# Output tiles of a four-way token mixer in three parts instead of two, and the finishing of a recurrence's tiles spread over three chunks

## The chip, the cores and the metric

The kernel runs on one core of one Trainium2 chip. Its TensorE (matmuls, weight loads, transposes), VectorE, ScalarE, GpSimd (POOL) and SyncE (which only issues loads) run programs of their own and wait for one another on semaphores. The metric is the device time of one execution in microseconds; the time given is the median of the runs.

## The reference, cut to what matters

The program is two blocks over 512 tokens of 1024 features, in float32: two hybrid layers of attention and retention, then a feed-forward, a token mixer and a second feed-forward. Only the mixer's end is touched:

```
o_r = rwkv7_scan(r_h, split_heads(decay), k_h, v_h, kk, split_heads(a))
mu = jnp.mean(o_r, axis=-1, keepdims=True)
var = jnp.mean(jnp.square(o_r - mu), axis=-1, keepdims=True)
gn = ((o_r - mu) * lax.rsqrt(var + RWKV_GN_EPS)).reshape(B, T, G) * rwkv_ln_w + rwkv_ln_b
bonus = (jnp.sum(r_h * k_h * split_heads(rwkv_r_k), axis=-1, keepdims=True) * v_h).reshape(B, T, G)
y_rwkv = (gn + bonus) * g_r
...
y = jnp.concatenate([y_pool, y_hgrn, y_rwkv, y_gla], axis=-1).astype(u.dtype)
return y @ w_out
```

Four mixers give 256 features each. Three of them (pool, hgrn, gla) are finished when the fourth, the RWKV-7 recurrence with a state per head, still has its chunks to run. Then all 1024 features are multiplied by `w_out` and added to x.

## The kernel before

All data is feature-major, 128 partitions by 512 tokens a tile, but the recurrence works token-major. A product in float32 is made of three passes over rounded operands: high by high, high by low, low by high (`three_passes`, trace lines L468 to L470). A weight unit is loaded by SyncE into one of four raw slots (L2624), ScalarE rounds it to its high part (`w_high`, L1944 through the helper line L1924), VectorE subtracts to get the low part (`w_low`, L1177); three such pairs of slots exist. `use()` on VectorE and ScalarE splits the unit two ahead of the one now used. SyncE asks for unit n once unit n - 4 is split.

The stretch of the change is `recurrence`. It has eight chunks of 64 tokens (c = 0 to 7); two chunks make a tile of 128 tokens (t = c // 2). In each chunk:

- TensorE waits for the state S of this chunk, makes "carried" from it (L1097) and the state's part of the tile's output (L1103, called the state's read here). VectorE adds W1 to carried, which gives U (L1864).
- For all but the last chunk TensorE makes the "S step" from U (L1112); VectorE turns it into the next S with an addition and a multiplication by the fade (L1868, L1871), which ScalarE made ahead (L2446).
- After an odd chunk TensorE adds the tile's own products (L1121, L1125, called the tile's output here); ScalarE copies it to SBUF. `finish_tile` then works on it: VectorE takes mean and variance (its first step), ScalarE the root, VectorE scales, gates and adds (its second step, "gating"), TensorE turns it to feature-major (`finish_tile` of TensorE, L1155), ScalarE and VectorE write its high and low part (`y_high`, `y_low`, the third step).

Beside this, TensorE has a filler: the output product of the six finished feature tiles (pool, hgrn, gla) for each of eight output tiles, 6 x 3 = 18 matmuls of 512 columns each, 144 in all. The generator `output_parts` hands it out in parts; every engine has a generator of that name and calls `next(filler)` at the same two places of a chunk: between carried and the S step, and at the chunk's end. What is left after chunk 7 is done in a row; then tile 3 is turned, and the last products (`mix last`) add the recurrence's two feature tiles to each output tile.

Each engine does its instructions in the order of its program, so that order, written by hand, decides who waits. Before the change TensorE's filler has two parts of nine matmuls a tile:

```
if k == 2:
    yield
```

and the second call of a chunk is left out in chunks 2, 4 and 6 (`ONE_PART`, L51, L1131). The turning of tile t - 1 stands right behind the output of tile t:

```
if t:
    finish_tile(m, t - 1)
```

VectorE does a tile's first step after the S of the even chunk that follows (L1872), and its second and third after the S of the odd chunk (L1874).

In the trace most lines are those of helpers: `group` (L450) for carried and the S step, `transposes` (L456), `act` (L1924), `tt` (L1177), `ts` (L1181), `reduce` (L1193). So go by the operands: `sb_kI,sb_W2T` is carried, `sb_kI,sb_rE` the state's read, `sb_tokB,sb_tokA` and `sb_kkE,sb_tokB` the S step, `sb_M_rk` and `sb_M_rb` the tile's output, `sb_shared,sb_y_rwkv` the turning, `sb_y_high,sb_w_high` and its like the filler. S, S1 and the fades lie in `sb_kI`, U in `sb_kkE`, the recurrence's tiles in `sb_y_rwkv`, the eight output tiles are added to `sb_x`.

Of the kernel before, what the change touches and what calls it, by code (L numbers as in the profile page):

```python
# [11 lines left out]
ALU = mybir.AluOpType  # L12
# [6 lines left out]
KT = D // P  # L19
TT = SEQ // P  # L20
# [29 lines left out]

ONE_PART = (2, 4, 6)  # L51

# [376 lines left out]
def tensor_engine(e, s, mem, units):  # L429
# [633 lines left out]
    def recurrence(m):  # L1063
# [8 lines left out]
        def output_parts():  # L1072
            for f in range(KT):
                i = take(("mix out", f), ("mix added", f))
                held.add(i)
                n, high, low = next_unit()
                for k in range(6):
                    p.wait_ge(*of(*y_signal[k]))
                    last = three_passes(banks[i][:, :], (high[:, blk(k)], low[:, blk(k)]),
                                        (m.y_high[:, k, :], m.y_low[:, k, :]), k == 0, k == 5)  # L1080
                    if k == 2:
                        yield
                last.then_inc(*p.up("weights used", n))
                p.mark("mix out", f)
                held.discard(i)
                yield
# [3 lines left out]
        for c in range(n_chunks):  # L1090
# [14 lines left out]
            made.then_inc(*p.up("S read", c))  # L1105
            next(filler, None)
            if c < n_chunks - 1:
# [6 lines left out]
            if c % 2 == 1:  # L1114
# [13 lines left out]
                held.discard(o)  # L1128
                if t:
                    finish_tile(m, t - 1)  # L1130
            if c not in ONE_PART:  # L1131
                next(filler, None)
        for _ in filler:
# [32 lines left out]
def vector_engine(e, s, mem, units):  # L1166
# [5 lines left out]
    def bank(*key):  # L1172
        return mem.banks[s.bank[key]]
# [641 lines left out]
    def recurrence(m):  # L1815
# [7 lines left out]
        for k, (name, f) in enumerate((name, f) for name in ("hgrn", "gla") for f in range(2)):  # L1823
            v.wait_ge(*of("y high", name, f))
            stt(m.y_low[:, 2 + k, :], bank("turned y", name, f)[:, :], mem.col(name + "_norm", f), m.y_high[:, 2 + k, :],
                ALU.mult, ALU.subtract, "y low", name, f)

        def output_parts():
            for f in range(KT):
                use()  # L1830
                yield
                v.wait_ge(*of("mix out", f))
                tt(x[:, f, :], x[:, f, :], bank("mix out", f)[:, :], ALU.add, "mix added", f)
                yield

        def finish_tile(t):
# [20 lines left out]

        filler, finishing = output_parts(), iter(())
        n_chunks = SEQ // CHUNK
        for c in range(n_chunks):  # L1860
            t, r = c // 2, slice(64 * (c % 2), 64 * (c % 2) + 64)
            if c:
                v.wait_ge(*of("carried", c))
                tt(m.U[r, t, :], bank("carried", c)[r, 0:G], m.W1[r, t, :], ALU.add, "U", c)  # L1864
            next(filler, None)
            if c < n_chunks - 1:
                v.wait_ge(*of("S step", c))
                tt(m.S1, tiles(bank("S step", c)[:, 0:G]), m.S, ALU.add, *STEP)  # L1868
                v.wait_ge(*of("faded", c))
                v.wait_ge(*of("S read", c))  # L1870
                tt(m.S, m.S1, m.fades[c % 2], ALU.mult, "S", c + 1)  # L1871
            next(finishing, None)  # L1872
            if c % 2 == 1:
                for _ in finishing:  # L1874
                    pass
                finishing = finish_tile(t)
                if c == n_chunks - 1:
                    next(finishing)
                    next(finishing)
            if c not in ONE_PART:  # L1880
                next(filler, None)
        for _ in filler:
            pass
        for _ in finishing:
            pass
        for f in range(KT):
# [25 lines left out]
def scalar_engine(e, s, mem, units, t):  # L1912
# [499 lines left out]
    def recurrence(m):  # L2412
# [9 lines left out]
        def output_parts():  # L2422
            for f in range(KT):
                use()
                yield
                yield

        def finish_tile(i):
            var = small[:, 132 + 8 * i:136 + 8 * i]
            a.wait_ge(*of("rwkv var", i))  # L2430
            act(var, var, "rwkv root", i, func=ACT.Sqrt, scale=1.0 / 64, bias=GN_EPS)
            yield
            yield
            part = (slice(None), slice(6, 8), blk(i))
            a.wait_ge(*of("turned y", "rwkv", i))
            act(m.y_high[part], tiles(bank("turned y", "rwkv", i)[:, 0:G]), "y high", "rwkv", i)
            yield

        filler, finishing = output_parts(), iter(())
        n_chunks = SEQ // CHUNK  # L2440
        for c in range(n_chunks):
            if c < n_chunks - 1:
                if c >= 2:
                    a.wait_ge(*of("S", c - 1))
                for f in range(2):
                    act(m.fades[c % 2][:, f, :], mem.table("same_head"), "faded", c,  # L2446
                        scale=m.eB[:, f, 64 * c + 63:64 * c + 64])
            next(filler, None)
            next(finishing, None)
            if c % 2 == 1:  # L2450
                i = c // 2
                a.wait_ge(*of("rwkv out", i))
                act(m.y_tok["rwkv"][:, i, :], bank("rwkv out", i)[:, 0:G], "rwkv out landed", i)
                for _ in finishing:
                    pass
                finishing = finish_tile(i)
                if c == n_chunks - 1:
                    next(finishing)
                    next(finishing)
            if c not in ONE_PART:  # L2460
                next(filler, None)
        for _ in filler:
            pass
        for _ in finishing:
            pass
        for f in range(KT):
# [305 lines left out]
```

## Time and profile before

| what | us or share |
|---|---|
| median of 3 runs (1722.51 to 1725.03) | 1723.39 |
| the profiled execution, its own time | 1722.58 |
| its span, from the first to the last instruction | 1720.8 |
| TensorE busy | 96% |
| VectorE busy | 50% |
| ScalarE busy | 39% |
| mean granted clock of TensorE | 0.982 |
| the recurrence's stretch, from chunk 0 to the start of the last products | 1253.58 to 1325.74 |

The table is read so: a busy TensorE is the rule, and the shares are means over stages with different limits. The mean granted clock says how far TensorE ran at its full 2.4 GHz; at 0.50 it runs at 1.2 GHz. The other times are counted from the span's start.

### The profile page before, as it was taken

Reading aid. Unit: us, or ns where it says so; the run is one execution under the profiler, and the core shown is the slowest. Engines: PE = TensorE matmul, PEld = TensorE weight load, DVE = VectorE, ACT = ScalarE, POOL = GpSimd, SP = SyncE. Lnnn points to the kernel's source line nnn. Section 1 sums busy time; section 2 is a strip of 40 time slices with the busy share of each in tenths; the row PEclk is TensorE's granted clock in tenths of the full one; section 3 lists DMA queues with packets and bytes.
Section 4 is the critical chain, followed back from the end, with each engine's and each line's share of the span. In section 5 each row is a group of like instructions: output and inputs, shape, how many; then the busy total and the mean of one; then the engine's idle time right before and its main releaser. Section 6 shows DMA issues by size and latency. Waiting matters only on the chain.

```text
span 1720.8 us, 23811 instructions
## 1 busy us (share of the span) xinstructions
PE 1653.3 (96%) x9528; PEld 1339.7 (78%) x9528; DVE 862.6 (50%) x1169; ACT 668.9 (39%) x1017; POOL 119.0 (7%) x126
## 2 busy tenths in 40 slices
PE   7999999999999999999999999999988899999997
PEld 6777778877777778888888877877866688888886
DVE  5633445552444745544433578577546454444333
ACT  6144564314665433333323455346323333333221
POOL 0001001000100200000000400001410100000000
PEclk9999999999999999999999999998989999999998
DMA  5412212331222223333333422210011132333331
GB/s 180 147 50 86 86 50 86 110 123 61 87 62 74 74 86 98 98 98 98 89 89 105 138 74 70 60 62 1 4 44 62 51 110 96 98 98 92 101 97 54
DMA packets 40751, 144.15 MB, mean 84 GB/s; under 512 B 4816, under 2 KB 4832, under 8 KB 40256
## 3 DMA queue, kind: packets, MB, share of 16 engines
q1 hardware_dynamic: 37008, 130.87, 24.2%
q0 software_dynamic: 2192, 8.87, 1.7%
q10 hardware_dynamic: 1440, 2.88, 0.5%
q8 instruction: 76, 1.25, 0.3%
q14 instruction: 35, 0.29, 0.0%
HBM read 140.50 MB, written 2.10 MB: 83 GB/s over the span
## 4 chain that ended last, share of the span: by engine, by line
PE 79%; DVE 12%; ACT 5%; issue 1%; POOL 1%; DMA 1%; ACTq 0%; DVEq 0%; POOLq 0%
PE bank L468 23%; PE bank L469 22%; PE bank L470 22%; PE bank L450 3%; DVE sb_w_low L1177 2%; PE bank L965 2%; PE bank L456 2%; DVE sb_E L1177 1%; ACT sb_w_high L1924 1%; PE bank L686 1%; PE bank L665 1%; PE bank L622 1%; DVE sb_xg_low L1185 1%; DVE sb_x L1177 1%; DVE sb_rot L1177 1%
## 5 line engine op out<-in xcount | busy, mean ns | idle before, releaser
L1177 DVE TENSOR_TENSOR sb_w_low<-sb_raw,sb_w_high 128x1024 fp32r<-128x1024 f32 (+1 forms) x253 | 309.3, 1223 | 388.6 <-ACT sb_w_high L1924 382.8
L468 PE MATMUL bank<-sb_xg_high,sb_w_high 128*128 128x512 f32 x1176 | 468.9, 399 | 24.0 <-DVE sb_xg_low L1185 15.2
L470 PE MATMUL bank<-sb_xg_high,sb_w_low 128*128 128x512 f32 x1176 | 461.3, 392 | 0.0
L469 PE MATMUL bank<-sb_xg_low,sb_w_high 128*128 128x512 f32 x1176 | 461.2, 392 | 0.0
L1924 ACT ACTIVATE sb_w_high<-sb_raw 128x1024 fp32r<-128x1024 f32 (+1 forms) x253 | 263.2, 1040 | 358.2 <-PE bank L470 327.9
L468 PEld LDWEIGHTS bank<-sb_xg_high,sb_w_high 128*128 128x128 f32 x1176 | 222.8, 189 | 90.4 <-issue 31.9
L470 PEld LDWEIGHTS bank<-sb_xg_high,sb_w_low 128*128 128x128 f32 x1176 | 222.7, 189 | 47.7
L469 PEld LDWEIGHTS bank<-sb_xg_low,sb_w_high 128*128 128x128 f32 x1176 | 223.0, 190 | 44.5
L470 PE MATMUL bank<-sb_h_high,sb_w_low 128*128 128x512 f32 x352 | 136.9, 389 | 0.0
L469 PE MATMUL bank<-sb_h_low,sb_w_high 128*128 128x512 f32 x352 | 136.9, 389 | 0.0
L468 PE MATMUL bank<-sb_h_high,sb_w_high 128*128 128x512 f32 x352 | 136.9, 389 | 0.0
L2501 POOL TENSOR_TENSOR sb_square_sum<-sb_square_sum,sb_square 128x512 f32<-128x512 f32 x34 | 44.7, 1314 | 959.1 <-ACT sb_square L1924 883.6
L468 PE MATMUL bank<-sb_w_high,sb_xg_high 128*128 128x512 f32 x256 | 102.8, 402 | 0.2 <-DVE sb_w_low L1177 0.2
L469 PE MATMUL bank<-sb_w_low,sb_xg_high 128*128 128x512 f32 x256 | 99.9, 390 | 0.0
L470 PE MATMUL bank<-sb_w_high,sb_xg_low 128*128 128x512 f32 x256 | 99.7, 390 | 0.0
L468 PEld LDWEIGHTS bank<-sb_h_high,sb_w_high 128*128 128x128 f32 x352 | 66.1, 188 | 13.8
L469 PEld LDWEIGHTS bank<-sb_h_low,sb_w_high 128*128 128x128 f32 x352 | 66.1, 188 | 13.7
L470 PEld LDWEIGHTS bank<-sb_h_high,sb_w_low 128*128 128x128 f32 x352 | 66.1, 188 | 13.7
L1924 ACT ACTIVATE sb_h_high<-sb_up 128x512 fp32r<-128x512 f32 x44 | 27.8, 632 | 118.1 <-DVE sb_up L1177 118.1
L1177 DVE TENSOR_TENSOR sb_up<-bank,sb_inv_rms 128x512 f32<-128x512 f32 x44 | 30.4, 692 | 80.9 <-PE bank L470 80.2
L1924 ACT ACTIVATE sb_gate<-sb_gate 128x512 f32<-128x512 f32 x44 | 27.8, 632 | 94.8 <-DVE sb_gate L1177 94.8
L468 PEld LDWEIGHTS bank<-sb_w_high,sb_xg_high 128*128 128x128 f32 x256 | 48.0, 188 | 17.9 <-issue 7.4
(338 smaller groups left out, 1966.9 us busy)
## 6 DMA issues: line engine op xcount, KB each, us to landing
sb_raw<-w_ffn_in SPq DMA_DIRECT2D x88, 512.0 KB, 3.5
sb_raw<-w_ffn_out SPq DMA_DIRECT2D x32, 512.0 KB, 3.5
sb_raw<-w_tok SPq DMA_DIRECT2D x24, 512.0 KB, 3.9
sb_raw<-w_mix_f SPq DMA_DIRECT2D x18, 512.0 KB, 3.6
sb_raw<-w_rot SPq DMA_DIRECT2D x16, 512.0 KB, 3.7
sb_raw<-w_qk SPq DMA_DIRECT2D x16, 512.0 KB, 3.5
sb_raw<-w_out SPq DMA_DIRECT2D x16, 512.0 KB, 3.4
sb_raw<-w_ffn_out SPq DMA_DIRECT2D x16, 384.0 KB, 3.2
```

Of the source, the lines that this page charges most:

```text
L450: made = e.matmul(out, lhsT, rhs, start=n == 0, stop=n == len(pairs) - 1)
L456: made = e.transpose(banks[i][:, blk(n)], in_, mem.ident)
L468: e.matmul(out, w[0], v[0], start=first, stop=False)
L469: e.matmul(out, w[0], v[1], start=False, stop=False)
L470: return e.matmul(out, w[1], v[0], start=False, stop=last)
L622: made = e.matmul(out[k], m.feat["rk"][r, f, blk(j)], m.feat["rq"][r, f, j * P:], start=part == 0, stop=part == 1)
L665: e.matmul(out[k], m.qT[r, j, blk(q)], m.kT[r, j, 0:keys], start=True, stop=True).then_inc(*p.up("scores", n, 2 * j + k, q))
L686: made = e.matmul(out[64 * k:64 * k + 64, blk(q)], m.tok["av"][:, key, h * ATT_DIM:(h + 1) * ATT_DIM], m.probT[:, 2 * (q % 2) + k, blk(key ...
L965: made = e.matmul(out(banks[i], t, c), left(t, c), right(t, c), start=True, stop=True)
L1177: e.tensor_tensor(out, a, b, op).then_inc(*v.up(*signal))
L1924: e.activation(out, in_, func, bias=bias, scale=scale, accum_out=accum).then_inc(*a.up(*signal))
L2501: e.tensor_tensor(out, a, b, op).then_inc(*g.up(*signal))
```

## The change

TensorE's filler has three parts a tile, of six matmuls each, and both calls of every chunk are kept, so that two parts are made in each chunk. The turning of tile 0 moves to chunk 4 and that of tile 1 to chunk 6, both between the state's read and the first part; tile 2 is turned after the loop, and tile 3 at the very end as before. On VectorE a finished tile t has its variance step in the chunk after its output, its gating in the chunk after that, and its low part in the third; ScalarE's root and high part are moved to match. VectorE adds an output tile to x at the call after the one in which TensorE ends it, and its splits stand at the middle call of a tile.

```diff
@@ tensor_engine, output_parts
-                    if k == 2:
+                    if k in (1, 3):
                         yield
@@ tensor_engine, recurrence
             made.then_inc(*p.up("S read", c))
-            next(filler, None)
+            if c in (4, 6):
+                finish_tile(m, c // 2 - 2)
+            next(filler)
...
                 held.discard(o)
-                if t:
-                    finish_tile(m, t - 1)
-            if c not in ONE_PART:
-                next(filler, None)
+            next(filler)
+        finish_tile(m, TT - 2)
         for _ in filler:
             pass
         finish_tile(m, TT - 1)
@@ vector_engine, recurrence
+        def add_output(f):
+            v.wait_ge(*of("mix out", f))
+            tt(x[:, f, :], x[:, f, :], bank("mix out", f)[:, :], ALU.add, "mix added", f)
+
         def output_parts():
             for f in range(KT):
+                if f:
+                    add_output(f - 1)
+                yield
                 use()
                 yield
-                v.wait_ge(*of("mix out", f))
-                tt(x[:, f, :], x[:, f, :], bank("mix out", f)[:, :], ALU.add, "mix added", f)
-                yield
+                yield
+            add_output(KT - 1)
...
-        filler, finishing = output_parts(), iter(())
+        filler, finishing = output_parts(), [finish_tile(i) for i in range(TT)]
...
-            next(finishing, None)
-            if c % 2 == 1:
-                for _ in finishing:
-                    pass
-                finishing = finish_tile(t)
-                if c == n_chunks - 1:
-                    next(finishing)
-                    next(finishing)
-            if c not in ONE_PART:
-                next(filler, None)
+
+            if c % 2 == 0:
+                if t >= 1:
+                    next(finishing[t - 1])
+                if t >= 2:
+                    next(finishing[t - 2])
+            elif t >= 1:
+                next(finishing[t - 1])
+            next(filler)
+        next(finishing[TT - 1])
+        next(finishing[TT - 2])
+        next(finishing[TT - 1])
         for _ in filler:
             pass
-        for _ in finishing:
-            pass
+        next(finishing[TT - 1])
@@ scalar_engine, recurrence
         def output_parts():
             for f in range(KT):
+                yield
                 use()
                 yield
                 yield
...
-            next(filler, None)
-            next(finishing, None)
+            next(filler)
+            i = c // 2
             if c % 2 == 1:
-                i = c // 2
                 a.wait_ge(*of("rwkv out", i))
                 act(m.y_tok["rwkv"][:, i, :], bank("rwkv out", i)[:, 0:G], "rwkv out landed", i)
-                for _ in finishing:
-                    pass
-                finishing = finish_tile(i)
-                if c == n_chunks - 1:
-                    next(finishing)
-                    next(finishing)
-            if c not in ONE_PART:
-                next(filler, None)
+            else:
+                if i >= 2:
+                    tile_high(i - 2)
+                if i >= 1:
+                    tile_root(i - 1)
+            next(filler)
+        tile_high(TT - 2)
+        tile_root(TT - 1)
         for _ in filler:
             pass
-        for _ in finishing:
-            pass
+        tile_high(TT - 1)
```

## Rows read from the trace of the kernel before

**Rows 1.** The page's busy table: busy time, share of the span, instructions.

```profile
PE 1653.3 (96%) x9528; PEld 1339.7 (78%) x9528; DVE 862.6 (50%) x1169; ACT 668.9 (39%) x1017; POOL 119.0 (7%) x126
```

**Rows 2.** TensorE's waits, 1253.5 to 1326: total, times, longest, in us.

```profile
PE bank L456 <- DVE sb_y_rwkv L1177: 5.7, 3, 2.5
...
PE bank L450 <- DVE sb_kI L1177: 3.2, 3, 1.1
```

**Rows 3.** Windows of 1 us: five engines' busy times, granted clock, DMA share, GB/s.

```profile
1283.00:1284.00 1.00, 1.00 (x5) 0.81 (x4) 0.30 (x1) 0.60 (x2) 0.00 (x0) 0.50 0.00 0
...
1300.00:1301.00 1.00, 0.66 (x3) 0.69 (x4) 0.20 (x1) 0.00 (x0) 0.00 (x0) 0.51 0.24 94
...
1315.00:1316.00 1.00, 0.40 (x3) 0.43 (x4) 0.42 (x1) 0.00 (x0) 0.00 (x0) 1.00 0.00 0
```

**Rows 4.** Timeline, 1280 to 1316: start, duration, engine, operation, idle time before it.

```profile
1280.53 0.43 DVE L1177 TENSOR_TENSOR sb_kI<-sb_kI 128x256 f32<-128x256 f32 x1
...
1282.76 0.48 PE L456 MATMUL bank<-sb_shared,sb_y_rwkv 128*128 128x128 f32 x2 [1.75 <-DVE sb_y_rwkv L1177]
...
1286.76 0.65 PE L450 MATMUL bank<-sb_kI,sb_W2T 128*64 128x128 f32 x4
...
1300.34 0.66 PE L456 MATMUL bank<-sb_shared,sb_y_rwkv 128*128 128x128 f32 x2 [2.51 <-DVE sb_y_rwkv L1177]
...
1304.20 0.65 PE L450 MATMUL bank<-sb_kI,sb_W2T 128*64 128x128 f32 x4
...
1315.61 0.41 PE L456 MATMUL bank<-sb_shared,sb_y_rwkv 128*128 128x128 f32 x2 [1.45 <-DVE sb_y_rwkv L1177]
```

**Rows 5.** Timeline of chunk 1 on TensorE, 1262 to 1268.

```profile
1262.25 0.65 PE L450 MATMUL bank<-sb_kI,sb_W2T 128*64 128x128 f32 x4
...
1263.27 0.50 PE L468 MATMUL bank<-sb_y_high,sb_w_high 128*128 128x512 f32 x1
...
1265.53 0.48 PE L450 MATMUL bank<-sb_tokB,sb_tokA 64*128 64x128 f32 x2
...
1266.62 0.33 PE L1121 MATMUL bank<-sb_tokB,sb_M_rk 64*64 64x64 f32 x4
...
1267.69 0.50 PE L468 MATMUL bank<-sb_y_high,sb_w_high 128*128 128x512 f32 x1
```

**Rows 6.** Timeline of the tail on TensorE, 1317 to 1326.

```profile
1317.93 0.39 PE L468 MATMUL bank<-sb_y_high,sb_w_high 128*128 128x512 f32 x1
...
1324.05 0.38 PE L456 MATMUL bank<-sb_shared,sb_y_rwkv 128*128 128x128 f32 x2
...
1325.74 0.47 PE L468 MATMUL bank<-sb_y_high,sb_w_high 128*128 128x512 f32 x1 [1.31 <-DVE sb_y_low L1177]
```

**Rows 7.** Timeline from chunk 2's S step to chunk 3's U.

```profile
1273.24 0.49 PE L450 MATMUL bank<-sb_tokB,sb_tokA 64*128 64x128 f32 x2
...
1275.47 0.65 PE L450 MATMUL bank<-sb_kI,sb_W2T 128*64 128x128 f32 x4 [1.07 <-DVE sb_kI L1177]
...
1277.55 0.20 ACT L1924 ACTIVATE sb_small<-sb_small 128x4 f32<-128x4 f32 x1 [6.59 <-DVE sb_small L1193]
1277.62 0.43 DVE L1177 TENSOR_TENSOR sb_kkE<-bank,sb_W 64x256 f32<-64x256 f32 x1
```

**Rows 8.** Groups by form, 1253.5 to 1325.7: count, busy us, mean ns, idle before.

```profile
L1177 DVE TENSOR_TENSOR sb_w_low<-sb_raw,sb_w_high 128x768 fp32r<-128x768 f32 x6 | 5.7, 958 | 2.7 <-ACT sb_w_high L1924 2.4
L1924 ACT ACTIVATE sb_kI<-sb_mixer,sb_eB 128x128 f32<-128x128 f32 x14 | 5.6, 402 | 0.8
L1177 DVE TENSOR_TENSOR sb_x<-sb_x,bank 128x512 f32<-128x512 f32 x8 | 5.5, 687 | 10.1 <-PE bank L470 9.9
...
L1924 ACT ACTIVATE sb_w_high<-sb_raw 128x768 fp32r<-128x768 f32 x6 | 5.1, 844 | 5.7 <-PE bank L470 5.4
...
L1177 DVE TENSOR_TENSOR sb_y_low<-bank,sb_y_high 128x256 fp32r<-128x256 f32 x4 | 1.7, 424 | 3.5 <-ACT sb_y_high L1924 3.4
```

**Rows 9.** DMA issues, 1250 to 1330: size, median us from issue to landing.

```profile
sb_raw<-w_mix_out_rwkv SPq DMA_DIRECT2D x2, 512.0 KB, 3.6
```

More of the change, by code:

```diff
@@ L49 @@
 ATT_STEPS = [(j, q) for j in range(ATT_HEADS // 2) for q in range(TT)]
-ONE_PART = (2, 4, 6)
 OUT_PIECES = ((0, 2), (2, 4), (4, 6), (6, 7), (7, 8))
@@ L2426, in output_parts, with tile_root @@
                 yield
-        def finish_tile(i):
+        def tile_root(i):
             var = small[:, 132 + 8 * i:136 + 8 * i]
@@ L2431, in finish_tile, with tile_high @@
             act(var, var, "rwkv root", i, func=ACT.Sqrt, scale=1.0 / 64, bias=GN_EPS)
-            yield
-            yield
+        def tile_high(i):
             part = (slice(None), slice(6, 8), blk(i))
@@ L2436, in finish_tile @@
             act(m.y_high[part], tiles(bank("turned y", "rwkv", i)[:, 0:G]), "y high", "rwkv", i)
-            yield
-        filler, finishing = output_parts(), iter(())
+        filler = output_parts()
         n_chunks = SEQ // CHUNK
@@ L2447, in recurrence @@
                         scale=m.eB[:, f, 64 * c + 63:64 * c + 64])
-            next(filler, None)
-            next(finishing, None)
+            next(filler)
+            i = c // 2
             if c % 2 == 1:
-                i = c // 2
                 a.wait_ge(*of("rwkv out", i))
                 act(m.y_tok["rwkv"][:, i, :], bank("rwkv out", i)[:, 0:G], "rwkv out landed", i)
-                for _ in finishing:
-                    pass
-                finishing = finish_tile(i)
-                if c == n_chunks - 1:
-                    next(finishing)
-                    next(finishing)
-            if c not in ONE_PART:
-                next(filler, None)
+            else:
[3 more added lines that the diff above has]
+                    tile_root(i - 1)
+            next(filler)
+        tile_high(TT - 2)
+        tile_root(TT - 1)
         for _ in filler:
             pass
-        for _ in finishing:
-            pass
+        tile_high(TT - 1)
         for f in range(KT):
```

## The prediction

> **What bounds the kernel now.** I read the page's busy table first: TensorE is busy for 96% of the span [rows 1], so the change can only win where TensorE is idle or slowly clocked. The diff touches the recurrence of the mixers alone; the waits of TensorE in that stretch (1253.5 to 1326 us) show what is to be had there: 5.7 us in three waits of the turning of a tile for its gating (L1155), and 3.2 us in three waits of "carried" for the new state S (L1096) [rows 2]. Next the windows: the granted clock is 0.50 at 1283 us and 0.51 at 1300 us, that is 1.2 GHz, and 1.00 (2.4 GHz) at 1315 us [rows 3]. The turnings just before those stretches had idled 1.75, 2.51 and 1.45 us [rows 4]: the two longer waits were followed by the lower clock, the shortest not. Last the timeline, chunk by chunk, for what a step costs.
>
> From chunk 1 [rows 5]: carried and the state's read take 1.02 us (1262.25 to 1263.27), nine filler matmuls 2.26 (to 1265.53), the S step 1.09 (to 1266.62), the tile's output 1.07 (to 1267.69). In a long row the filler goes faster: 27 matmuls from 1317.93 to 1324.05 are 6.12 us, 0.227 each [rows 6]. So nine would be 2.04, and each interruption of the filler costs 0.22; a part of six is then 6 x 0.227 + 0.22 = 1.58 us.
>
> **What the change removes.** (a) The S waits. S is ready 2.23 us after the S step's start (1273.24 to 1275.47) [rows 7]. Chunks 2, 4 and 6 now issue no filler between an S step and the next carried, so TensorE waits about 1.08 three times. After the change a part stands there: 1.09 + 1.58 = 2.67 is over 2.23, and the 3.2 us go. In odd chunks the tile's output lies there as well.
>
> (b) The waits for gating. Now tile t's turning is queued right behind tile t+1's output. VectorE starts the gating only after S (1280.53 + 0.43 = 1280.96), and the turning that waits for it starts at 1282.76 [rows 4], 1.8 later. After the change the turning of tile 0 stands in chunk 4 and that of tile 1 in chunk 6, behind a part (1.58) and carried (1.02), one chunk after the gating. With a = the S step's start in chunk 3, gating is ready at a + 2.23 + 1.8 = 4.03, and TensorE comes to the turning at 1.09 + 1.07 + 1.58 + 1.02 = 4.76: covered by 0.7. Tile 2's turning comes after the loop's last part: an output and a part (2.65) against 1.8 for the gating behind U, covered by 0.8. The 5.7 us go.
>
> (c) The slow clock behind two of those waits. Turning and nine matmuls took 4.00 us (1282.76 to 1286.76) and 3.86 (1300.34 to 1304.20) [rows 4], against 2.26 for the nine at full clock and about 0.2 for two transposes: 1.5 and 1.4, together 2.9 us.
>
> **What it adds.** (d) Interruptions. The same 144 filler matmuls stand in 13 rows before (2, 2, 1, 2, 1, 2, 1, 2 by chunk, the last joined to the tail) and in 16 plus a tail after: 4 x 0.22 = 0.9 us.
>
> (e) Waits for U. VectorE works in order, and U of an odd chunk stands behind what the even chunk does after S. There the cover shrinks from nine matmuls to six: with a now the S step's start in the even chunk, TensorE wants U at a + 1.09 + 1.58 + 1.02 + 1.58 = 5.27.
> - Chunk 3: only the first step of tile 0 precedes U, as before the change, when U began 2.15 us after carried (1277.62, 1275.47) [rows 7]. U is ready at a + 2.23 + 2.15 + 0.43 + 0.05 = 4.86: no wait, with 0.4 to spare.
> - Chunk 5: behind it now also tile 0's y_low (0.42) and the third output tile's addition (0.69) [rows 8], with gaps of about 0.1 each: 4.86 + 0.52 + 0.79 = 6.17. A wait of 0.9 us.
> - Chunk 7: before U stand tile 2's first step, tile 1's y_low, and the split of the seventh output unit, which waits for ScalarE's high part. ScalarE reaches that only after the root, which ends 2.28 us after S (1277.55 + 0.20 - 1275.47) [rows 7]. Then 0.84 for the high part, 0.96 for the low part [rows 8], U 0.43 and about 0.28 of gaps: 2.23 + 2.28 + 0.84 + 0.96 + 0.43 + 0.28 = 7.02. A wait of 1.75 us; the tile's output (L1117) and the last part stand behind it.
>
> These 2.65 us are bounded below by nothing (if the shorter queue's gaps vanish and parts run longer) and above by the same with the clock falling at both (rival 1). I take 2.65, since every term has a row of the same shape.
>
> **Moved at no cost.** The additions (eight) and splits keep their number. Weights: a unit's split (unit f+2 at call 3f+2 of the filler, used from call 3f+7) precedes its first use by five calls, some 10 us; the split takes 0.84 + 0.96. SP's loads are released by these splits; the last two output units, of 3.6 us each [rows 9], are asked for in chunks 3 and 5 and used 20 us or more later, and the first of the feed-forward follows in chunk 7, still over 10 us ahead; without that cover a late unit would cost up to 3.6. POOL has nothing until the squares. On ScalarE the next chunk's fade (two of 0.4 [rows 8]) stands behind the root; it ends some 3.3 us after S, and S needs it 5 us after. PSUM: an output tile holds its bank for a chunk and a half; of eight banks at most two are held, and the tightest reuse, the S step of chunk 5 in the bank of the third output tile, waits for an addition that precedes the U it needs anyway. In the tail 48 matmuls (10.9 us) instead of 27 stand ahead of tile 3's turning; VectorE has there tile 3's two steps (2.1 + 1.6), three splits (0.96 for 768 columns and, scaled by that, 1.3 for each of two with 1024), two additions (1.6) and a y_low (0.5), 9.4 in all, with the gating first: still covered. The last wait, from turning (1324.05) to the first last product (1325.74) [rows 6], stays.
>
> **Sum.** 3.2 + 5.7 + 2.9 - 0.9 - 2.65 = 8.25 us. The profiled execution of before took 1722.58 us (span 1720.8); with the gain 1714.3. The median of the runs is 0.8 above it, so the forecast is 1723.39 - 8.25 = 1715.1 us.
>
> **Rivals.**
> 1. The clock falls behind the new waits. Chunk 7's 1.75 us equals the wait that was followed by 1.2 GHz, and is over the 1.45 that was not [rows 4]. For it: behind it comes only the tile's output, 64-column matmuls. Against: six full matmuls stand ahead of it, where before it was the tile's output that preceded the idle time, and the waits of 1.08 kept the clock. Price 1.5 from (c): 6.75 us of gain, 1716.6; at chunk 5 too, 5.3 and 1718.1. The Trainium skill's Perfetto Trace Analysis, Matmul Optimizations, says that this engine's power follows its use, so matmuls should run back to back in batches; by that rule alone shorter batches with waits speak against this change, and it would give 1718.1. The trace agrees only for the two longest waits.
> 2. The new waits don't come: then the gain is 8.25 + 2.65 = 10.9 and the time 1712.5. Against it: VectorE's order is fixed and each term is measured.
> 3. The change doesn't do what it says, since TensorE's idle time only changes place: a turning or a split turns up late in two or three chunks, at 1.5 to 2.5 each, as today [rows 2]. With 5.7 us back, 2.5 are left: 1720.9, no difference. Against it are the covers of 0.7 and 0.8 in (b).
> 4. Slower: VectorE becomes the ring. Over a pair of chunks it has two U (0.9), two S (2.0), 2.1 + 1.6 + 0.5 for tiles and about 2.4 for splits and additions, 9.5 us, against 2 x (1.02 + 3.16 + 1.09) + 1.07 = 11.6 on TensorE. To end 3.4 us slower, the three pairs from chunk 2 on would have to lose 11.7 us more, 3.9 each beyond the 2.65 counted: VectorE would have to stand waiting, in its order, 6 us of each pair. A wait of ScalarE's high part behind the root is the only such place, and comes once. Price: 1727 or more.
>
> **Numbers.** Forecast 0.50; rival 1 0.32; rival 2 0.06; rival 3 0.07; rival 4 0.05. 0.2% (3.4 us) is about what a measurement of this kernel can tell from no change. Faster: 0.50 + 0.32 + 0.06 = 0.88; same 0.07; slower 0.05. The range goes from rival 2 (1712.5) to rival 1 at both places (1718.1), a little wider for the runs' spread: 1712.4 to 1718.4.
>
> **What would show it.** TensorE's waits at L1096 for S and at L1155 for gating gone; a wait of about 0.9 us at the S step of chunk 5 and of 1.75 at the tile's output of chunk 7, both for U (L1864); clock 1.00 from chunk 1 to the end; 16 rows of six filler matmuls at 1.58; the last products starting 8 us earlier against the recurrence's start. Wrong if the turnings still wait, if chunk 3 waits for U, or if the clock falls where no wait of 1.75 stands.

## The result and the profile after

The changed kernel takes 1713.44 us (median of 4 runs, 1711.98 to 1715.15) beside 1723.02 us (4 runs, 1722.51 to 1725.03) for the kernel before: a ratio of 0.9948, interval 0.9931 to 0.9965, that is 9.6 us less (6.0 to 11.9). The forecast was 1715.1 us, 8.25 less. The profiled execution took 1714.84 us, with a span of 1713.0.

Line numbers have moved: carried and the S step are L449 (L450 before), the turning L455 (L456), the filler's matmuls L467 to L469, the state's read L1102, the tile's output L1122 and L1126, VectorE's two-input operations L1176, ScalarE's L1930.

The page's busy table of the changed kernel: busy time, share of the span, instructions.

```profile
PE 1654.2 (97%) x9528; PEld 1339.7 (78%) x9528; DVE 862.6 (50%) x1169; ACT 669.0 (39%) x1017; POOL 118.8 (7%) x126
```

The counts are those of [rows 1] and the work is the same: what went is idle time. TensorE's waits in the recurrence of the changed kernel, from 1253.5 to 1326 us:

```profile
PE bank L1102 <- DVE sb_kI L1201: 4.8, 1, 4.8
PE bank L1122 <- DVE sb_kkE L1176: 1.7, 1, 1.7
PE bank L467 <- DVE sb_y_low L1176: 1.2, 1, 1.2
PE bank L449 <- DVE sb_kkE L1176: 0.9, 1, 0.9
```

Both groups of [rows 2] are gone: no turning waits for the gated tile and no carried for S. Two waits are new, both for U (sb_kkE on VectorE): 0.9 us at the S step of chunk 5 and 1.7 at the tile's output of chunk 7. The first and third stood in the kernel before too: 4.8 ahead of chunk 0, and the last product's y_low, 1.31 in [rows 6].

Next the timeline of the changed kernel, in order of time: a whole part of six matmuls ahead of an S step, the step from S step to carried that used to wait, then U and S step of chunks 3 and 5, the queue on VectorE ahead of U in chunk 7, and the four turnings.

```profile
1266.15 0.50 PE L467 MATMUL bank<-sb_y_high,sb_w_high 128*128 128x512 f32 x1
...
1267.72 0.48 PE L449 MATMUL bank<-sb_tokB,sb_tokA 64*128 64x128 f32 x2
...
1274.07 0.48 PE L449 MATMUL bank<-sb_tokB,sb_tokA 64*128 64x128 f32 x2
...
1276.74 0.65 PE L449 MATMUL bank<-sb_kI,sb_W2T 128*64 128x128 f32 x4
...
1278.45 0.43 DVE L1176 TENSOR_TENSOR sb_kkE<-bank,sb_W 64x256 f32<-64x256 f32 x1
...
1279.33 0.49 PE L449 MATMUL bank<-sb_tokB,sb_tokA 64*128 64x128 f32 x2
...
1284.10 0.44 PE L455 MATMUL bank<-sb_shared,sb_y_rwkv 128*128 128x128 f32 x2
...
1292.14 0.46 PE L449 MATMUL bank<-sb_tokB,sb_tokA 64*128 64x128 f32 x2 [0.91 <-DVE sb_kkE L1176]
...
1296.88 0.44 PE L455 MATMUL bank<-sb_shared,sb_y_rwkv 128*128 128x128 f32 x2
...
1302.95 0.20 ACT L1930 ACTIVATE sb_small<-sb_small 128x4 f32<-128x4 f32 x1 [5.21 <-DVE sb_small L1192]
...
1303.27 0.84 ACT L1930 ACTIVATE sb_w_high<-sb_raw 128x768 fp32r<-128x768 f32 x1
...
1304.14 0.96 DVE L1176 TENSOR_TENSOR sb_w_low<-sb_raw,sb_w_high 128x768 fp32r<-128x768 f32 x1 [0.70 <-ACT sb_w_high L1930]
1305.21 0.43 DVE L1176 TENSOR_TENSOR sb_kkE<-bank,sb_W 64x256 f32<-64x256 f32 x1
...
1305.69 0.33 PE L1122 MATMUL bank<-sb_tokB,sb_M_rk 64*64 64x64 f32 x4 [1.72 <-DVE sb_kkE L1176]
...
1308.25 0.38 PE L455 MATMUL bank<-sb_shared,sb_y_rwkv 128*128 128x128 f32 x2
...
1319.37 0.38 PE L455 MATMUL bank<-sb_shared,sb_y_rwkv 128*128 128x128 f32 x2
```

The reader is to see three things. A row without a bracket did not wait, and all four turnings are such rows. The part of six took 1.57 us (1266.15 to 1267.72), and S step to carried 2.67 (1274.07 to 1276.74). And in chunk 7 U ran in the order that the prediction gave it: root (1302.95), high part (1303.27), low part (1304.14), U (1305.21).

Last the windows of the changed kernel, with the granted clock behind the five engines' busy times: at the start of the recurrence, and at the wait of 1.72 us.

```profile
1260.00:1262.00 2.00, 2.00 (x9) 1.78 (x8) 1.17 (x2) 1.81 (x5) 0.00 (x0) 0.50 0.01 4
...
1264.00:1266.00 2.00, 2.00 (x11) 1.24 (x9) 0.55 (x2) 0.00 (x0) 0.00 (x0) 0.69 0.32 73
...
1304.00:1305.00 1.00, 0.00 (x0) 0.00 (x0) 0.86 (x1) 0.11 (x1) 0.00 (x0) 1.00 0.00 0
1305.00:1306.00 1.00, 0.31 (x10) 0.31 (x12) 0.76 (x4) 0.00 (x0) 0.00 (x0) 1.00 0.00 0
1306.00:1307.00 1.00, 1.00 (x31) 0.93 (x26) 0.93 (x3) 0.12 (x1) 0.00 (x0) 1.00 0.77 168
```

Behind the new wait the clock stays at 1.00 in this profile. At the start TensorE runs at 1.2 GHz (0.50) until 1265 us, 9 us from the state's read of chunk 0. In the kernel before, whose chunk 0 began at 1253.58, it was back at 1.00 within 6 us:

```profile
1260.00:1262.00 2.00, 2.00 (x10) 1.59 (x9) 0.98 (x3) 0.01 (x1) 0.00 (x0) 1.00 0.41 100
```

The first two parts of six therefore took 2.86 us each instead of 1.57 (1257.35 to 1260.21, and 1262.21 to 1265.07). The prediction has no term for this.

**Where the span's 7.8 us went** (1720.8 to 1713.0). The recurrence, from the state's read of chunk 0 to the start of the last products, took 64.63 us after (1256.31 to 1320.94) and 72.16 before (1253.58 to 1325.74, [rows 6]): 7.53 less. What comes ahead of it, in code that is the same, took 2.73 longer in this execution, and what follows 3.0 less.

### The profile page after: what moved, and what is told of

The parts are those of the page before. It is cut to its first block, busy times and chain, and to the rows that moved or that the text cites. A ratio compares the mean times of both kernels' runs of the same rounds, so it can differ in the third digit from the quotient of the medians.

```text
span 1713.0 us, 23811 instructions
## 1 busy us (share of the span) xinstructions
PE 1654.2 (97%) x9528; PEld 1339.7 (78%) x9528; DVE 862.6 (50%) x1169; ACT 669.0 (39%) x1017; POOL 118.8 (7%) x126
## 4 chain that ended last, share of the span: by engine, by line
PE 81%; DVE 11%; ACT 5%; issue 1%; POOL 1%; DMA 0%; ACTq 0%; DVEq 0%; POOLq 0%
PE bank L467 24%; PE bank L468 23%; PE bank L469 23%; PE bank L449 3%; DVE sb_w_low L1176 2%; PE bank L964 2%; PE bank L455 1%; PE bank L685 1%; ACT sb_w_high L1930 1%; PE bank L664 1%; PE bank L621 1%; DVE sb_E L1176 1%; DVE sb_xg_low L1184 1%; PE bank L809 1%; DVE sb_rot L1176 1%
## 5 line engine op out<-in xcount | busy, mean ns | idle before, releaser
L1176 DVE TENSOR_TENSOR sb_w_low<-sb_raw,sb_w_high 128x1024 fp32r<-128x1024 f32 (+1 forms) x253 | 311.2, 1230 | 386.7 <-ACT sb_w_high L1930 380.8
L467 PE MATMUL bank<-sb_xg_high,sb_w_high 128*128 128x512 f32 x1176 | 468.7, 399 | 22.7 <-DVE sb_xg_low L1184 14.2
L469 PE MATMUL bank<-sb_xg_high,sb_w_low 128*128 128x512 f32 x1176 | 461.5, 392 | 0.0
L1930 ACT ACTIVATE sb_w_high<-sb_raw 128x1024 fp32r<-128x1024 f32 (+1 forms) x253 | 263.2, 1040 | 354.5 <-PE bank L469 323.6
L467 PEld LDWEIGHTS bank<-sb_xg_high,sb_w_high 128*128 128x128 f32 x1176 | 222.6, 189 | 89.8 <-issue 32.0
L469 PEld LDWEIGHTS bank<-sb_xg_high,sb_w_low 128*128 128x128 f32 x1176 | 222.8, 189 | 47.4
L469 PE MATMUL bank<-sb_h_high,sb_w_low 128*128 128x512 f32 x352 | 136.9, 389 | 0.0
L467 PE MATMUL bank<-sb_h_high,sb_w_high 128*128 128x512 f32 x352 | 136.9, 389 | 0.0
L467 PE MATMUL bank<-sb_w_high,sb_xg_high 128*128 128x512 f32 x256 | 103.4, 404 | 0.2
L469 PE MATMUL bank<-sb_w_high,sb_xg_low 128*128 128x512 f32 x256 | 99.9, 390 | 0.0
L467 PEld LDWEIGHTS bank<-sb_h_high,sb_w_high 128*128 128x128 f32 x352 | 66.1, 188 | 13.8
L469 PEld LDWEIGHTS bank<-sb_h_high,sb_w_low 128*128 128x128 f32 x352 | 66.1, 188 | 13.8
L1930 ACT ACTIVATE sb_h_high<-sb_up 128x512 fp32r<-128x512 f32 x44 | 27.8, 632 | 118.1 <-DVE sb_up L1176 118.1
L1176 DVE TENSOR_TENSOR sb_up<-bank,sb_inv_rms 128x512 f32<-128x512 f32 x44 | 30.4, 692 | 80.8 <-PE bank L469 80.2
L1930 ACT ACTIVATE sb_gate<-sb_gate 128x512 f32<-128x512 f32 x44 | 27.8, 632 | 94.9 <-DVE sb_gate L1176 94.9
L467 PEld LDWEIGHTS bank<-sb_w_high,sb_xg_high 128*128 128x128 f32 x256 | 48.3, 189 | 18.0 <-issue 7.6
```

Of the source, the lines that this page charges most:

```text
L467: e.matmul(out, w[0], v[0], start=first, stop=False)
L469: return e.matmul(out, w[1], v[0], start=False, stop=last)
L1176: e.tensor_tensor(out, a, b, op).then_inc(*v.up(*signal))
L1930: e.activation(out, in_, func, bias=bias, scale=scale, accum_out=accum).then_inc(*a.up(*signal))
```

## The experiments

"Slow" below is the time at 1.2 GHz in the recurrence, read from the windows. Nearly half of it is lost: at the slow start of the changed kernel a filler matmul begins every 0.43 us, at full clock every 0.23. Comparisons are with the kernel before on the same chip. Three theories were to be told apart: that the gain is waits taken away less waits for U (the prediction); that the clock behind the waits decides (rival 1); and, once the start was seen to be slow, that what lies ahead of the recurrence matters as much. The expectations name one more, that the even filler is what pays.

**The change again, and its two parts alone.** after_again is the changed kernel once more. e1 keeps the old halves of an output tile and the old ONE_PART, and has only the turning spread over chunks. e2 is the kernel before with the three parts and both calls in each chunk, and no moved turning. e3 is the change with U first: on VectorE the second filler step of an even chunk stands behind the next chunk's U, and so does the y_low of a tile.

```
e1, against the changed kernel            e2, against the kernel before
-                    if k in (1, 3):      -                    if k == 2:
+                    if k == 2:           +                    if k in (1, 3):
                         yield                                     yield
...
-            next(filler)                 -            if c not in ONE_PART:
+            if c not in ONE_PART:        -                next(filler, None)
+                next(filler)             +            next(filler, None)
```

```
e3, VectorE, against the changed kernel
-            next(filler)
             if c < n_chunks - 1:
+                if c % 2:
+                    next(filler)
+                next(filler)
                 v.wait_ge(*of("S step", c))
...
-            if c % 2 == 0:
-                if t >= 1:
-                    next(finishing[t - 1])
+            if t >= 1:
+                next(finishing[t - 1])
+            if c % 2:
                 if t >= 2:
                     next(finishing[t - 2])
-            elif t >= 1:
-                next(finishing[t - 1])
-            next(filler)
+                if c == n_chunks - 1:
+                    next(filler)
+                    next(filler)
+                next(filler)
```

after_again, expected:

> The changed kernel once more, beside the variants. By the forecast's terms (3.2 us of S waits, 5.7 of turning waits and 2.9 of slow clock behind them removed; 0.9 of interruptions and 2.6 of new waits for U added) it is 8 to 9.5 us faster than before. In its profile: no wait of TensorE for S or for a turning, waits for U of 0.9 us in chunk 5 and 1.7 in chunk 7. The rival theory (the even filler, two equal parts in every chunk, is what pays) expects the same time here.

e1_turn_only, expected:

> Only the spreading of the tiles' finishing, with the old filler of two parts of nine and no second part in chunks 2, 4 and 6. By the forecast's terms the turning waits (5.7) and the slow clock behind them (2.9) go, the S waits (3.2 in three) stay, and no wait for U comes, since U stands only behind the first step and a low part and nine matmuls cover it: 8.6 us faster than before, 1714.4, as fast as the whole change within 1 us. The rival theory (the even filler is what pays) expects most of the gain to be missing: under 4 us faster, 1719 or more.

e2_parts_only, expected:

> Only the three parts a tile with two parts in each chunk; a tile's finishing and turning stand where they stood. By the forecast's terms the S waits (3.2) go, four interruptions (0.9) come, U waits 0.4 us in chunk 5 and 1.7 in chunk 7, and the turnings wait as before (5.7) with the slow clock behind them: within 0.5 us of before, 1722.8. The rival theory (the even filler is what pays) expects 4 us faster or more.

e3_u_first, expected:

> The whole change, but VectorE takes the low part of the tile before last and the even chunk's second piece of filler work (addition or split) only after the next chunk's U. By the forecast's terms both waits for U (0.9 and 1.7) go and nothing else moves: 2.6 us faster than the change, 10.9 faster than before, about 1712. If instead the waits for U are set by the first step alone, or what is put off comes due at the next S or turning, it stays within 1 us of the change.

Measured, five rounds each, with the profile's stretch of the recurrence:

| kernel | us | ratio to before, interval | recurrence, us | slow, us |
|---|---|---|---|---|
| after_again | 1713.23 | 0.9944 [0.9924, 0.9965] | 65.06 | 9.7 |
| e1_turn_only | 1713.3 | 0.9947 [0.9926, 0.9968] | 62.90 | 3.1 |
| e2_parts_only | 1720.26 | 0.9992 [0.9977, 1.0007] | 68.86 | 9.2 |
| e3_u_first | 1710.87 | 0.9933 [0.9913, 0.9953] | 60.14 | 3.3 |

TensorE's waits in the recurrence, first of e1:

```profile
PE bank L1104 <- DVE sb_kI L1204: 4.5, 1, 4.5
PE bank L451 <- DVE sb_kI L1179: 3.2, 3, 1.1
PE bank L469 <- DVE sb_y_low L1179: 1.9, 1, 1.9
```

of e2:

```profile
PE bank L455 <- DVE sb_y_rwkv L1175: 4.4, 3, 2.2
PE bank L1120 <- DVE sb_kkE L1175: 1.7, 1, 1.7
...
PE bank L449 <- DVE sb_kkE L1175: 0.4, 1, 0.4
```

and of e3:

```profile
PE bank L1102 <- DVE sb_kI L1201: 4.9, 1, 4.9
PE bank L467 <- DVE sb_y_low L1176: 1.2, 1, 1.2
PE bank L449 <- DVE sb_x L1176: 0.3, 1, 0.3
```

The spread turning alone (e1) takes the turnings' waits away, leaves S at 3.2, and is as fast as the whole change. The three parts alone (e2) take the S waits away, bring waits for U of 2.1 us, leave the turnings 4.4 us, and no difference from before can be measured. So the gain is the moved turning's, and that the even filler pays is ruled out. One part of e2's expectation missed: the turnings were to wait 5.7 us with the slow clock behind them, and they waited 4.4 with the clock at 1.00. In the change the parts win 3.2 on S and pay 2.63 for U and 0.3 to 0.85 in interruptions, next to nothing on balance. Where the waits for U are removed by order (e3), no wait for U or S of over 0.3 is left and the parts do pay. Against after_again that is 2.4 us by the medians; the two intervals overlap, so by time alone it isn't settled, but the waits that went add up to it.

e1 and e3 have nearly the same slow time, so they also give the price of interruptions: 62.90 - 60.14 = 2.76 = S waits 3.2 - 0.3 (the new one at L449) + 0.7 (the last wait, 1.88 in e1, 1.18 in e3) - d, which makes d 0.85. The change itself against e1 gives less. In after_look (64.13, shown below) the start is slow for 4.1 us, 1.0 more than in e1, and one fall of the clock costs 1.6. Without these, e1 is 0.8 longer = 3.2 + 0.7 - 2.64 (waits for U) - d, which makes d 0.45. By the other two profiles of the change it is 0.3 to 0.4. So d lies between 0.3 and 0.85.

**Halves with the spread turning, both calls a chunk (e4).** The changed kernel with the parts undone, but a half at every call.

```
-                    if k in (1, 3):
+                    if k == 2:
                         yield
```

> The whole change with two parts of nine a tile instead of three of six: all 144 filler matmuls are made inside the loop, none is left for the tail. By the forecast's terms the waits for U go (nine matmuls cover them, 2.6 us back), but tile 3's variance, gating and turning have no cover: an addition, 2.1, a low part and 1.7 us of VectorE between the last part and the turning, some 5 us of wait, and the clock may fall behind it (1.5 to 3 us in the last products). 2.5 to 5.5 us slower than the change, 4 to 7 faster than before. If the tail's cover is worth nothing, it is as fast as the change or 2.6 faster.

Measured: 1717.4 us, 0.9969 [0.9956, 0.9982]. By the ratios that is 4.0 us slower than the change, as expected. The eight tiles' 16 halves are used up in the 16 calls, and next to nothing is left for the tail: the last tile's turning waits for its gating, and the clock falls behind that wait. Timeline, then windows of e4:

```profile
1318.17 0.69 PE L455 MATMUL bank<-sb_shared,sb_y_rwkv 128*128 128x128 f32 x2 [4.85 <-DVE sb_y_rwkv L1176]
```

```profile
1316.00:1318.00 2.00, 0.00 (x0) 0.00 (x0) 1.76 (x5) 0.17 (x1) 0.00 (x0) 1.00 0.00 0
...
1320.00:1322.00 2.00, 2.00 (x5) 1.63 (x6) 1.23 (x1) 0.45 (x1) 0.00 (x0) 0.50 0.04 12
```

The three parts are therefore not only there for S: with 24 thirds for 16 calls eight are left for the tail, and these cover the last gating. Halves can leave a cover as well: e1 keeps 27 matmuls for the tail by leaving out three calls, its last turning does not wait, and it pays with the S waits.

**A longer wait for U (e5).** Four needless memsets on VectorE stand ahead of U in chunk 7, to lengthen the wait that rival 1 is about.

```
             if c:
+                if c == n_chunks - 1:
+                    for half in range(4):
+                        memset(mem.square[:, half % 2, :], 0.0, *STEP)
                 v.wait_ge(*of("carried", c))
```

> The whole change with four needless memsets of 512 columns on VectorE ahead of U in chunk 7, so that TensorE's 1.7 us wait there becomes some 3.8. If the length of a wait decides whether the clock falls (the first rival's mechanism), TensorE runs at 1.2 GHz for some 3 us behind it and the kernel loses 2.1 plus 1.5 us: 3.6 slower than the change. If not, it loses 2.1 us alone and the granted clock stays 1.00 there.

Measured, three rounds: 1720.96 us, 0.9983 [0.997, 0.9995]. The wait is 4.3 us, 2.6 more than in the changed kernel, and now the clock falls. Timeline of e5, then its windows:

```profile
1307.48 0.48 PE L1122 MATMUL bank<-sb_tokB,sb_M_rk 64*64 64x64 f32 x4 [4.33 <-DVE sb_kkE L1176]
...
1312.11 0.56 PE L455 MATMUL bank<-sb_shared,sb_y_rwkv 128*128 128x128 f32 x2
```

```profile
1306.00:1307.00 1.00, 0.00 (x0) 0.00 (x0) 0.72 (x2) 0.00 (x0) 0.00 (x0) 0.50 0.86 332
...
1311.00:1312.00 1.00, 1.00 (x4) 0.71 (x3) 0.91 (x3) 0.00 (x0) 0.00 (x0) 0.50 0.00 0
```

By the ratios to before the loss against the change is about 6.5 us: 0.9983 - 0.9946 = 0.0037 of 1723 (after and after_again taken together). That is more than the 3.6 that were expected. The trace shows 4.9 of it: the wait's 2.6, and a clock at 1.2 GHz until 1312.5, about 5 us behind the wait's end. From the wait's end to the turning it is 4.63 us, against 2.56 in the changed kernel (1305.69 to 1308.25), and the stretch from this turning to the last is 0.2 longer. That is 2.3 lost, more than the 1.5 of the price. The recurrence agrees: 69.87 us, against 65.06 in after_again, whose start was slow for as long (9.6 and 9.7). The 1.6 left over aren't assigned; the intervals are as wide as that.

**The same kernels once more (before_look1, before_look2, e2_look, after_look).** Does a wait of 1.7 to 2.5 us always bring the clock down? Unchanged kernels, one profile each.

before_look1, expected:

> The kernel before, profiled again: which waits for a turning does the clock fall behind? If a wait's length decides, the falls come again behind the waits of 1.75 and 2.5 us and not behind 1.45: 2.9 us in each profile, as the forecast's term has it. If the wait's place in time decides as well (the waits of 2.2 us in the variant with the parts only had full clock behind them), the falls come behind other waits from one profile to the next, or at some of them only.

before_look2, expected:

> As the look before: the same falls behind the same two waits if length alone decides, other ones if not. The waits themselves stay at 5.7 us for the turnings and 3.2 for S in either case.

e2_look, expected:

> The variant with the three parts alone, profiled again: waits for turnings of 4.4 us in three, the longest 2.2, as in its first profile. If length alone decides, the clock stays full behind them again; if place decides as well, a fall may come, and the stretch is then some 1.5 us longer for each.

after_look, expected:

> The changed kernel, profiled a third time: waits for U of 0.9 and 1.7 us and none for S or a turning. Two profiles had full clock behind the 1.7 us; by the first rival it falls in some executions, at 1.5 us each.

Measured: 1722.32, 1722.62, 1723.6 and 1712.32 us, beside 1723.12 for before. Not always. In before_look1 the first turning waits as long as in [rows 4], and the clock stays; behind the second it falls. Timeline of before_look1, then its windows:

```profile
1283.60 0.41 PE L456 MATMUL bank<-sb_shared,sb_y_rwkv 128*128 128x128 f32 x2 [1.75 <-DVE sb_y_rwkv L1177]
...
1286.01 0.65 PE L450 MATMUL bank<-sb_kI,sb_W2T 128*64 128x128 f32 x4
...
1299.58 0.41 PE L456 MATMUL bank<-sb_shared,sb_y_rwkv 128*128 128x128 f32 x2 [2.52 <-DVE sb_y_rwkv L1177]
```

```profile
1283.00:1285.00 2.00, 1.40 (x7) 1.22 (x8) 0.85 (x2) 0.84 (x2) 0.00 (x0) 1.00 0.00 0
...
1301.00:1303.00 2.00, 2.00 (x7) 1.52 (x5) 0.00 (x0) 0.34 (x1) 0.00 (x0) 0.50 0.03 8
```

This gives the price of a fall from the same rows of one kernel: the turning and its nine matmuls took 2.41 us here (1283.60 to 1286.01) and in [rows 4] 4.00 behind the first fall and 3.86 behind the second, so 1.6 and 1.45 are lost.

In after_look the wait for U in chunk 7 is the same 1.72 us as in the first profile of the changed kernel, and here the clock does fall, for 3.4 us. From that wait's end to the last turning it is 15.30 us (1299.14 to 1314.44), against 13.68 in the first profile (1305.69 to 1319.37): 1.6 lost again. Timeline of after_look, then its windows:

```profile
1299.14 0.33 PE L1122 MATMUL bank<-sb_tokB,sb_M_rk 64*64 64x64 f32 x4 [1.72 <-DVE sb_kkE L1176]
```

```profile
1300.00:1301.00 1.00, 1.00 (x12) 0.84 (x9) 0.86 (x3) 0.38 (x1) 0.00 (x0) 0.66 0.75 283
1301.00:1302.00 1.00, 1.00 (x3) 0.74 (x3) 0.90 (x2) 0.00 (x0) 0.00 (x0) 0.50 0.37 148
```

e2_look repeats e2: turnings that wait up to 2.24 us with no fall. All the profiles together, for waits of over 1.4 us inside the recurrence (the wait ahead of chunk 0 aside):

| wait ahead of | length, us | profiles | clock fell in |
|---|---|---|---|
| the first turning, before | 1.75 | 3 | 2 |
| the second turning, before | 2.51 to 2.52 | 3 | 3 |
| the third turning, before | 1.45 to 1.46 | 3 | 0 |
| the turnings of e2 | 1.66 and 2.24 | 2 | 0 |
| the tile's output of chunk 7, after | 1.69 to 1.72 | 3 | 1 |
| the same in e2 | 1.71 to 1.72 | 2 | 0 |
| the same in e5 | 4.3 | 1 | 1 |
| the last products in e1 | 1.88 | 1 | 0 |
| carried of chunk 1 in e6 (below) | 2.69 | 1 | 0 |
| the last turning in e4 | 4.85 | 1 | 1 |

**The gate block behind the fence, and in small pieces (e6, e7).** The longest wait, 4.8 us ahead of chunk 0, stood behind a block of GpSimd on offset and gate, which all engines waited for: four operations of 256 columns, then three of 1024. e6 is e3 with that block moved from ahead of the recurrence into it. e7 cuts its three operations of 1024 columns into twelve of 256.

```
e6                                        e7, against e6
     def recurrence(m):                   -        tt(m.offset, m.offset, over_tiles(m.rows[:, 1, :]), ALU.add, *STEP)
+        fence("recurrence")              ...
         bonus = mem.small[:, 112:128]    +        for i in range(TT):
...                                       +            tt(m.offset[:, i, :], m.offset[:, i, :], m.rows[:, 1, :], ALU.add, *STEP)
                                          ...
```

e6_gate_later, expected:

> The variant with U first, and GpSimd's preparation of the gate and the offset (9.7 us) moved behind the recurrence's start, where all engines waited for it. TensorE's wait of 4.8 us ahead of chunk 0 goes, and with it the slow clock in chunks 0 and 1 (1.6 to 4.8 us in the profiles so far), while chunk 1 may wait 1.1 us for the low parts of the first six tiles: 5 to 8 us faster than the variant with U first, about 1704. If VectorE is slowed by GpSimd working beside it, or the gating now waits for the gate, the gain is under 3 us.

e7_small_pieces, expected:

> The variant with the gate later, but GpSimd's three instructions of 1024 columns (2.3 to 2.4 us each) cut into twelve of 256. In the profile of the variant before, VectorE's multiplication for S took 1.89 us beside GpSimd instead of 0.43, and ended with a GpSimd instruction. If VectorE with two inputs from SBUF waits for a whole GpSimd instruction, it now waits for at most some 0.6, TensorE's wait of 2.7 us for S in chunk 1 falls to about 1.2, and the kernel is 1 to 2 us faster than that variant. If GpSimd slows VectorE as long as it works, whatever its pieces, the wait stays near 2.7.

Measured, five rounds each: e6 1708.25 us, 0.9917 [0.9901, 0.9932]; e7 1706.17 us, 0.9905 [0.9884, 0.9926]. By the ratios e6 is 2.8 us below e3, where 5 to 8 were expected, and e7 2.1 below e6, where 1 to 2 were. The intervals of neighbours overlap, so these two steps rest on the traces. In e6 the wait ahead of chunk 0 and the slow start behind it are gone, and the granted clock is 1.00 all through the recurrence. But a wait of 2.7 us is new, in chunk 1. Timeline of e6 there, on VectorE, GpSimd and TensorE:

```profile
1254.37 2.34 POOL L2508 TENSOR_TENSOR sb_offset<-sb_offset,sb_g_tok 128x1024 f32<-128x1024 f32 x1
1254.55 0.42 DVE L1176 TENSOR_TENSOR sb_kI<-bank,sb_kI 128x256 f32<-128x256 f32 x1
1255.11 1.89 DVE L1176 TENSOR_TENSOR sb_kI<-sb_kI 128x256 f32<-128x256 f32 x1
1256.79 2.43 POOL L2508 TENSOR_TENSOR sb_g_tok<-sb_g_tok,sb_rows 128x1024 f32<-128x1024 f32 x1
...
1257.05 0.65 PE L449 MATMUL bank<-sb_kI,sb_W2T 128*64 128x128 f32 x4 [2.69 <-DVE sb_kI L1176]
```

The VectorE operation with both inputs in SBUF, 0.43 us elsewhere [rows 4], took 1.89: it ended 0.29 after the GpSimd operation that had begun ahead of it (1254.37 + 2.34 = 1256.71). The one with an input from PSUM (a bank) took 0.42 beside the same GpSimd operation. The Trainium skill's SBUF — State Buffer, section "Who interferes with whom", states this: a VectorE instruction with two SBUF inputs contends with a GpSimd instruction that reads SBUF, and one with at most one, outside its two-port modes, doesn't; the order of issue decides who blocks. These rows agree, 1.89 against 0.42. So the case came that the expectation had set against the gain, VectorE slowed by GpSimd. In e7 a GpSimd piece is short, and its turn to wait comes as well. Timeline of e7, on VectorE, TensorE and GpSimd:

```profile
1256.96 0.43 DVE L1176 TENSOR_TENSOR sb_kI<-sb_kI 128x256 f32<-128x256 f32 x1
...
1257.44 0.65 PE L449 MATMUL bank<-sb_kI,sb_W2T 128*64 128x128 f32 x4 [1.23 <-DVE sb_kI L1176]
...
1258.66 0.96 DVE L1176 TENSOR_TENSOR sb_w_low<-sb_raw,sb_w_high 128x768 fp32r<-128x768 f32 x1
1258.86 1.35 POOL L2508 TENSOR_TENSOR sb_offset<-sb_offset,sb_rows 128x256 f32<-128x256 f32 x1
```

VectorE's times are back at 0.43 and 0.96, TensorE's wait is 1.2 instead of 2.7, and the GpSimd piece stretches (1.35; its neighbours 0.73). The recurrence takes 60.27 us, 61.76 in e6. What is left of the wait stands behind VectorE's low parts of the first six tiles, the last of which ends at 1256.30. e7 has the lowest median of the study, about 16 us below before (0.0095 of 1722.6).

## Why the prediction was right

The mechanism was the one forecast: the waits that were to go went, and those that were to come came, at their sizes. The terms that are less firm are the clock's and the interruptions'. The result is 1.7 us under the forecast, inside its range, and that closeness is in part luck (below).

- **(a) S waits, 3.2.** Right: gone, with S step to carried at 2.67 us, the number forecast. e1 shows them back at 3.2 when the parts are undone.
- **(b) Waits for gating, 5.7.** Right: all four turnings come without a wait, the third and fourth under the loop's last part and the tail. e4 shows what the tail's cover was worth: without it the last turning waits 4.85.
- **(c) Slow clock behind the turnings, 2.9.** Right for the profile that it was read from, but no constant. Against the 2.41 us of the profile without a fall there, the two cost 1.6 and 1.45, together 3.05. One of the two further profiles of before has only one, and a profile of the change has one behind its new wait, so the forecast's sign of a clock at 1.00 from chunk 1 on did not hold in every profile.
- **(d) Interruptions, 0.9.** Right in kind, perhaps too large: 0.85 by e1 against e3, 0.3 to 0.45 by e1 against the change. A part takes 1.57 us at full clock, forecast 1.58.
- **(e) Waits for U, 0.9 and 1.75, none in chunk 3.** Right: 0.91, 1.72 and none. In chunk 7 the low part waits for ScalarE's high part behind the root, as the chain of terms said.
- **Rival 1** is not false but occasional: the clock fell behind the 1.72 in one of three profiles, at 1.6 us against the 1.5 of its price; never behind the 0.91. Its form with both falls, 1718.1, which the Trainium skill's Perfetto Trace Analysis, Matmul Optimizations, was weighed for, did not come: behind the slow start, short batches of six matmuls kept the clock at 1.00 wherever no wait stood between them. At the start itself shorter batches may matter (below).
- **Rival 2** did not come. e3 is what it would have been. **Rivals 3 and 4** fall with the waits: none moved to another place, and VectorE did not become the ring.

The recurrence of the profiled pair adds up to 3.2 + 5.7 + 3.05 - 0.85 - 2.63 + 0.1 (the last wait) - 1.6 = 7.0, or 7.5 with 0.3 for the interruptions, against 7.53 measured. The last term is the one that the prediction missed: the start of the recurrence ran slow for 8.9 us instead of 5.5, and nearly half the difference is lost. Over all profiles that start was slow for 5.5, 4.1 and 5.5 us before, for 8.9, 9.7 and 4.1 after, for 9.2 and 9.3 in e2, 9.6 in e5, 5.9 in e4, and for 3.1 and 3.3 in e1 and e3. It comes with the wait ahead of chunk 0: e6 and e7, without that wait, have none of it. What sets its length is open. All five starts of 8.9 us and more belong to kernels with parts of six (five of their seven profiles, none of five with parts of nine), so the shorter batches are a suspect. They don't decide alone: e3 and after_look have parts of six and a short start.

The number was helped by luck. In three profiles each the recurrence took 72.16, 70.02 and 72.15 us before and 64.63, 65.06 and 64.13 after, 6.8 less on average, where the forecast had 8.25 and the runs gave 9.6. The rest of the 9.6 can't be assigned: it lies in code that the change doesn't touch, or in the spread of the runs. Chunk 0 alone begins up to 4.4 us earlier or later in two profiles of the same kernel (1256.31 and 1251.88, after and after_look).

## What to carry to other kernels

Work that is spread over the steps of a recurrence is free only if, on each engine's queue, the next link of the chain still stands ahead of it: here U behind an addition and a split gave back 2.6 of the 3.2 us that the finer parts had won, and another order on VectorE took those waits away. Keep enough of the filler for the tail, where it is the only cover of the last gating. And follow a wait's cause past the fence: the longest one here was a block of GpSimd that nothing needed yet, and beside VectorE it did best in small pieces.

## What had not been expected of the hardware

- The length of a wait does not decide whether the granted clock falls behind it. It stayed at 1.00 behind 2.24 us (two profiles of e2), behind 1.88 (e1) and behind 2.69 (e6), and fell to 0.50 behind 1.72 and 1.75 in some profiles of the very kernels that kept it in others. It fell each time behind 2.51 (three profiles), 4.3 and 4.85. For waits of some 2 us a term for the clock is therefore a chance times some 1.5 us, and one profile doesn't tell the chance.
- After the same wait of 4.5 to 5.1 us ahead of chunk 0, TensorE went on at 1.2 GHz for 3.1 to 9.7 us, with no wait inside that time. Between profiles of one kernel it was 8.9, 9.7 and 4.1.
- Beside a GpSimd operation of 1024 columns, VectorE's 0.43 us became 1.89, and its split of 0.96 became 1.77; beside pieces of 256 columns neither stretched. Two low parts of 512 columns took 1.71 in e6 and e7, beside GpSimd's first operations of 256 columns, and 1.49 in the changed kernel with GpSimd idle.
